# Moving the low parts of combined weight blocks from GpSimd to VectorE, with a new order of VectorE's and ScalarE's work

**Profiler page.** How to read it: one execution, slowest core, us unless ns; L and a number is a source line. 1 busy time by engine, 2 the same in 40 slices (tenths; PEclk the granted TensorE clock), 3 DMA queues, 4 the chain that set the end, 5 groups by cost and what they waited for, 6 DMA issues and landing times.

```text
span 2010.1 us, 31741 instructions
## 1 busy us (share of the span) xinstructions
PE 1896.7 (94%) x12704; PEld 1788.6 (89%) x12704; DVE 1301.8 (65%) x1981; ACT 639.6 (32%) x901; POOL 304.2 (15%) x256
## 2 busy tenths in 40 slices
PE   6999978989999999999999999999996999999998
PEld 4998757889999999998799799799796999999998
DVE  5977657787847756766565565565567466575666
ACT  2325633232212212223332332332335334243342
POOL 0001010000000000000000010010004376393750
PEclk8999989989999999999999999999998999999999
DMA  8521044315334543323122122122111132222221
GB/s 286 165 66 42 2 147 132 98 50 167 126 105 126 164 129 101 115 85 108 53 83 85 53 83 85 53 83 85 53 53 42 36 91 74 83 77 91 76 69 69
DMA packets 213677, 185.46 MB, mean 92 GB/s; under 512 B 10993, under 2 KB 198833, under 8 KB 213553
## 3 DMA queue, kind: packets, MB, share of 16 engines
q1 hardware_dynamic: 209632, 172.27, 27.6%
q0 software_dynamic: 3616, 11.29, 1.7%
q10 hardware_dynamic: 305, 0.10, 0.0%
HBM read 176.42 MB, written 7.21 MB: 91 GB/s over the span
## 4 chain that ended last, share of the span: by engine, by line
PE 80%; DVE 14%; ACT 2%; issue 2%; DMA 1%; POOL 0%; DVEq 0%; SPq 0%; ACTq 0%; POOLq 0%
PE acc L668 49%; PE acc L1206 4%; PE mix L1121 4%; PE acc L1121 4%; PE acc L1237 2%; PE acc L1253 2%; DVE w_lo L2384 2%; PE acc L705 1%; DVE gs_lo L2394 1%; PE mix L1226 1%; DVE gate_up L2389 1%; PE mix L752 1%; PE mix L884 1%; PE mix L1206 1%; DVE tbuf L1992 1%
## 5 line engine op out<-in xcount | busy, mean ns | idle before, releaser
L668 PE MATMUL acc<-h_hi,w_hi 128*128 128x320 f32 x1504 | 350.0, 314 | 21.4 <-ACTq L1653 8.6
L668 PE MATMUL acc<-h_lo,w_hi 128*128 128x320 f32 x1504 | 346.6, 312 | 3.3 <-DVE h_lo L1942 2.1
L668 PE MATMUL acc<-h_hi,w_lo 128*128 128x320 f32 x1504 | 345.5, 311 | 0.0
L1315 ACT ACTIVATE w_hi<-raw 128x2048 fp32r<-128x2048 f32 x96 | 183.5, 1913 | 473.3 <-PE acc L668 451.9
L1856 DVE TENSOR_TENSOR w_lo<-raw,w_hi 128x2048 fp32r<-128x2048 f32 x96 | 220.0, 2291 | 148.0 <-ACT w_hi L1315 145.0
L668 PEld LDWEIGHTS acc<-h_hi,w_hi 128*128 128x128 f32 x1504 | 252.9, 190 | 26.4 <-issue 23.1
L668 PEld LDWEIGHTS acc<-h_lo,w_hi 128*128 128x128 f32 x1504 | 253.5, 190 | 6.0 <-DVE h_lo L1942 4.2
L668 PEld LDWEIGHTS acc<-h_hi,w_lo 128*128 128x128 f32 x1504 | 254.4, 190 | 0.0
L1966 DVE SCALAR_TENSOR_TENSOR xT<-acc,mod,xT 128x128 f32<-128x128 f32 (+2 forms) x312 | 117.9, 433 | 134.2 <-PE acc L668 131.2
L1992 DVE SCALAR_TENSOR_TENSOR tbuf<-ada_raw,scond,tbuf 128x256 f32<-128x256 f32 x392 | 172.7, 482 | 7.0
L2757 POOL TENSOR_TENSOR w_lo<-s_sum,w_hi 128x512 fp32r<-128x512 f32 x80 | 112.3, 1426 | 49.7 <-ACT w_hi L1600 49.6
(11 more groups left out here) (447 smaller groups left out, 4107.4 us busy)
## 6 DMA issues: line engine op xcount, KB each, us to landing
ada_raw<-in_l_w_ada_dram SPq DMA_DIRECT2D x68, 512.0 KB, 4.7
raw<-in_l_w_in_dram SPq DMA_DIRECT2D x64, 512.0 KB, 4.4
raw<-in_l_w_gate_dram SPq DMA_DIRECT2D x44, 512.0 KB, 4.0
raw<-in_l_w_up_dram SPq DMA_DIRECT2D x44, 512.0 KB, 5.2
raw<-in_l_w_out_dram SPq DMA_DIRECT2D x24, 512.0 KB, 4.5
raw<-in_l_w_down_dram SPq DMA_DIRECT2D x32, 384.0 KB, 3.7
raw<-in_l_w_ada_dram SPq DMA_DIRECT2D x18, 512.0 KB, 4.6
raw<-in_l_w_down_dram SPq DMA_DIRECT2D x16, 512.0 KB, 6.3
```

The lines of the kernel that those rows point to most:

```text
L668: last = mm(acc[:, 2 * r + b, 0:HALF], w[:, k * cols + col:k * cols + col + P], x[:, k, b * HALF:(b + 1) * HALF], start=(k == 0 and n == 0 ...
L1315: act(w_hi[s][:, :], raw[s][:, :], ACT.Copy).then_inc(S[f"w_hi{s}"], ac.up(f"w_hi{s}"))
```

**Starting point.**

- time, median of 3 runs: 2012.81 us (2007.88 to 2016.53)
- the profiled execution's own time: 2011.71 us
- its span in the profile: 2010.1 us
- busy: TensorE, VectorE, ScalarE, GpSimd: 1896.7, 1301.8, 639.6, 304.2 us
- mean granted clock of TensorE over the span: 0.974 of full speed
- the FFN of layer 1, from its first product to the last: about 1526 to 1996 us
- seven products of a panel with no wait among them (84 matmuls, in the chain that ended last): 12.33 us
- from one panel's `combine_last` to the next one's in a chunk (1763.71 to 1777.53): 13.82 us
- a pair of matmuls of 128x320 at full clock, in the timeline: 0.46 us, a new pair every 0.29 us

**Task.**

```python
def swiglu(h, w_gate, w_up, w_down):
    return (jax.nn.silu(h @ w_gate) * (h @ w_up)) @ w_down
...
    def trunk(x, cond, rope_att, rope_ret, caches):
        ...
        for i in range(DEPTH):
            ...
            x = x + g1 * mix
            h = rmsnorm(x, p["norm_ffn"]) * (1.0 + sc2) + sh2
            x = x + g2 * swiglu(h, p["w_gate"], p["w_up"], p["w_down"])
        return rmsnorm(x, final_norm), ctx_out
```

**Patch.** VectorE makes the low parts of `S2`, `S1` and `S3` in one instruction (`sums_low`, 128x1536, with `S2` and `S1` exchanged in `s_sum` so that the three stand side by side), and that of `S4` in another; GpSimd keeps only the four combinations, and starts a panel's once VectorE has made the low part of the `S4` before. In a panel VectorE now makes `both` and the two sums in `quad` (`combine_first`) between other low parts: before it does the low parts of `A22`, of `gs` and of the next panel's `A11`, which stood ahead of it. ScalarE's copy of the first product (`lone_product`) stands earlier in the first combined panel. At the start of the FFN, ScalarE does a small SiLU right after the root, and the last high part of the combined activations (`combined(3)`) comes behind the first panel's SiLU instead of ahead of it.

```diff
--- before.py
+++ after.py
@@ -437,7 +437,7 @@
         quarter = lambda s, m, j: raw_view(s)[:, j * KH:(j + 1) * KH, m * P:(m + 1) * P]
         as_block = lambda a: a.rearrange("p (k n) -> p k n", n=P)
         A11, S2, S1, S3, A12, S4, A22 = range(7)
-        SUMS = (S1, S2, S3, S4)
+        SUMS = (S2, S1, S3, S4)
         RIGHT = [(h_hi[:, 0:KH, LOW], h_lo[:, 0:KH, LOW])] + [(t_hi[:, n, :, :], t_lo[:, n, :, :]) for n in (1, 0, 2)] + [
             (h_hi[:, KH:, LOW], h_lo[:, KH:, LOW]), (h_hi[:, KH:, HIGH], h_lo[:, KH:, HIGH]), (h_hi[:, 0:KH, HIGH], h_lo[:, 0:KH, HIGH])]
         BANK_OF = (0, 1, 2, 3, 0, 2, 3)
@@ -1093,12 +1093,10 @@
                 seven[0] += 1
                 banks, _ = seven_banks(i, r)
                 for q in range(7):
-                    if q in (A11, A12):
-                        eng.wait_ge(S["lo_v"], pe.next("lo_v"))
-                    elif q == A22:
+                    if q == A22:
                         eng.wait_ge(S[f"w_lo{s}"], pe.next(f"w_lo{s}"))
                     else:
-                        eng.wait_ge(S["sums"], 8 * n + 5 + (S2, S1, S3, S4).index(q))
+                        eng.wait_ge(S["lo_v"], 4 * n + {A11: 1, S2: 2, S1: 2, S3: 2, A12: 3, S4: 4}[q])
                     if classic_before:
                         if q in (A11, S1):
                             r_ = r if q == A11 else 1 - r
@@ -1594,7 +1592,7 @@
                 if after:
                     eng.wait_ge(S["prod"], 7 * (after - 1) + q + 1)
                 if q in SUMS:
-                    eng.wait_ge(S["sums"], 8 * seven_at_[l, f] + {S2: 2, S1: 2, S3: 3, S4: 4}[q])
+                    eng.wait_ge(S["sums"], 4 * seven_at_[l, f] + {S2: 2, S1: 1, S3: 3, S4: 4}[q])
                 src = {A11: (0, 0), A12: (0, 1), A22: (1, 1)}.get(q)
                 src = quarter(s, *src) if src else as_block(s_sum[:, SUMS.index(q), :])
                 act(as_block(w_block(w_hi, q)), src, ACT.Copy).then_inc(S["blk_hi"], ac.up("blk_hi"))
@@ -1617,11 +1615,11 @@
                 eng.wait_ge(S["gu32_ready"], ac.next("gu32_ready"))
                 act(gs_hi[:, i, :], gate_up32[:, :], ACT.Copy).then_inc(S["gu_hi"], ac.up("gu_hi"))
 
+            def combined(j):
+                eng.wait_ge(S["t_sum"], ac.next("t_sum", 3))
+                act(t_hi[:, :, j, :], t_sum[:, j % 2, :, :], ACT.Copy).then_inc(S["t_hi"], ac.up("t_hi"))
+
             def modulate_seven(l):
-
-                def combined(j):
-                    eng.wait_ge(S["t_sum"], ac.next("t_sum", 3))
-                    act(t_hi[:, :, j, :], t_sum[:, j % 2, :, :], ACT.Copy).then_inc(S["t_hi"], ac.up("t_hi"))
 
                 for n, k in enumerate(PAIRED):
                     eng.wait_ge(S["normed"], ac.next("normed"))
@@ -1635,10 +1633,10 @@
                     if n in (4, 6):
                         combined((n - 4) // 2)
                 combined(2)
-                combined(3)
 
             def ffn_seven(l):
                 root()
+                act(ada_row[:, 1:2], ones[:, 0:1], ACT.Silu)
                 if l == 0:
                     eng.wait_ge(S["gain_ready"], ac.next("gain_ready"))
                 modulate_seven(l)
@@ -1652,6 +1650,8 @@
                             eng.wait_ge(S[ac.last], ac.ended())
                             eng.sem_inc(S[f"acc_free{r}"], ac.told(f"acc_free{r}"))
                             eng.sem_inc(S["silu_ready"], ac.told("silu_ready"))
+                            if f == 0:
+                                combined(3)
                             tile_of()
                             if f == 0:
                                 gu_high(i)
@@ -1660,10 +1660,11 @@
                             continue
                         if f == PLAIN:
                             block_hi(l, f, A12, 0)
+                            lone_product(tile[0] % 2, i, n)
                             act(h_hi[:, 0:KH, HIGH], t_last[:, :, :], ACT.Copy).then_inc(S["t_hi"], ac.up("t_hi"))
-                            gu_high(i - 1)
                             block_hi(l, f, S4, 0)
                             block_hi(l, f, A22, 0)
+                            gu_high(i - 1)
                         elif i == 0:
                             block_hi(l, f, A12, 0)
                             block_hi(l, f, S4, 0)
@@ -1674,9 +1675,10 @@
                         following = i + 1 < nf
                         if following:
                             block_hi(l, f + 1, A11, n + 1)
-                        lone_product(tile[0] % 2, i, n)
-                        if i and f > PLAIN:
-                            gu_high(i - 1)
+                        if f > PLAIN:
+                            lone_product(tile[0] % 2, i, n)
+                            if i:
+                                gu_high(i - 1)
                         if following:
                             for q in (S2, S1, S3, A12):
                                 block_hi(l, f + 1, q, n + 1)
@@ -2385,6 +2387,14 @@
                 name = f"w_lo{s}" if q == A22 else "lo_v"
                 ins.then_inc(S[name], v.up(name))
 
+            def sums_low(l, f, q, n):
+
+                eng.wait_ge(S["blk_hi"], 7 * seven_at_[l, f] + q + n)
+                one, at = KH * P, SUMS.index(q)
+                cols = slice(q % 4 * one, (q % 4 + n) * one)
+                ins = tt(w_lo[q // 4][:, cols], s_sum[:, at:at + n, :].rearrange("p a n -> p (a n)"), w_hi[q // 4][:, cols].bitcast(f32), ALU.subtract)
+                ins.then_inc(S["lo_v"], v.up("lo_v"))
+
             def gu_made():
                 ins = tt(gate_up32[:, :], quad[:, 0:2, :].rearrange("p a n -> p (a n)"), quad[:, 2:4, :].rearrange("p a n -> p (a n)"), ALU.mult)
                 ins.then_inc(S["gu32_ready"], v.up("gu32_ready"))
@@ -2394,14 +2404,17 @@
                 ins = tt(gs_lo[:, i, :], gate_up32[:, :], gs_hi[:, i, :].bitcast(f32), ALU.subtract)
                 ins.then_inc(S["gu_ready"], v.up("gu_ready"))
 
-            def combine_first(i, n):
+            def combine_first(i, n, between, after):
+
                 banks, _ = seven_banks(i, tile[0] % 2)
                 eng.wait_ge(S["prod"], 7 * n + 2)
                 eng.wait_ge(S["silu2"], 3 * n + 1)
                 tt(both, lone, banks[1], ALU.add).then_inc(S["post"], v.up("post"))
+                between()
                 eng.wait_ge(S["prod"], 7 * n + 3)
                 eng.wait_ge(S["post"], v.made["post"])
                 tt(quad[:, 3, :], both, banks[2], ALU.add).then_inc(S["post"], v.up("post"))
+                after()
                 eng.wait_ge(S["prod"], 7 * n + 4)
                 eng.wait_ge(S["post"], v.made["post"])
                 tt(quad[:, 3, :], quad[:, 3, :], banks[3], ALU.add).then_inc(S["post"], v.up("post"))
@@ -2417,6 +2430,11 @@
                 eng.wait_ge(S["post"], v.made["post"])
                 eng.wait_ge(S["gu_ready"], v.made["gu_ready"])
                 gu_made()
+
+            def last_low():
+                eng.wait_ge(S["t_hi"], v.next("t_hi"))
+                ins = tt(h_lo[:, 0:KH, HIGH], t_last[:, :, :], h_hi[:, 0:KH, HIGH].bitcast(f32), ALU.subtract)
+                ins.then_inc(S["t_lo"], v.up("t_lo"))
 
             def ffn_seven(l):
                 rms(D, split_lo)
@@ -2437,28 +2455,26 @@
                             if f == 0:
                                 gu_low(i)
                                 block_lo(l, PLAIN, A11)
+                                sums_low(l, PLAIN, S2, 3)
                             continue
                         if f == PLAIN:
                             block_lo(l, f, A12)
-                            eng.wait_ge(S["t_hi"], v.next("t_hi"))
-                            ins = tt(h_lo[:, 0:KH, HIGH], t_last[:, :, :], h_hi[:, 0:KH, HIGH].bitcast(f32), ALU.subtract)
-                            ins.then_inc(S["t_lo"], v.up("t_lo"))
+                            combine_first(i, n, last_low, lambda: sums_low(l, f, S4, 1))
+                            block_lo(l, f, A22)
                             gu_low(i - 1)
-                            block_lo(l, f, A22)
                         elif i == 0:
                             block_lo(l, f, A12)
+                            sums_low(l, f, S4, 1)
                             block_lo(l, f, A22)
+                            combine_first(i, n, lambda: None, lambda: None)
                         else:
                             combine_last(i - 1, n - 1)
-                            block_lo(l, f, A22)
                             seven_gu(n - 1)
-                        following = i + 1 < nf
-                        if following:
+                            sums_low(l, f, S4, 1)
+                            combine_first(i, n, lambda: gu_low(i - 1), lambda: block_lo(l, f, A22))
+                        if i + 1 < nf:
                             block_lo(l, f + 1, A11)
-                        if i and f > PLAIN:
-                            gu_low(i - 1)
-                        combine_first(i, n)
```

(17 more changed lines are left out.)

**Effect.** The kernel now needs 1.4% less time.

The changed kernel takes 1984.55 us (median of 4 runs, 1982.62 to 1985.97) against 2013.95 us for the kernel before, run beside it. The ratio is 0.9858 with a 95% interval of 0.9833 to 0.9882, so about 29 us are gone.

What follows compares the result with a forecast made beforehand. It took TensorE as the limit where the change acts. Gains of 14.5 us in the panels and 6.8 + 2.5 us at the FFN's start sum to 23.8 us, giving 1989 us, 8 times in 10 between 1982 and 1999.

Steps and rivals of the forecast that it cites:

- the two places: TensorE loses time waiting for VectorE's first addition in 13 panels (16.9 us) and idling before the FFN's second panel (8.58 us).
- the order that it named: In a panel, VectorE's first addition (`both`) comes right behind the second product, so TensorE's panel waits should go; gain 14.5 us.
- The start: FFN start: SiLU no longer behind GpSimd or a table load, 6.8 us less idling; 2.5 us more because the clock holds.
- The panels: Panels with TensorE waiting 16.9 us for VectorE's first addition: the new order leaves 2.4 us of it, gain 14.5 us.
- The price for VectorE: Four more low parts a panel, about 2.8 us; VectorE's panel comes to 9 to 12 us, under 12.33 of seven products.
- VectorE should get much of that back: In a panel, GpSimd loses 5.51 us of work; VectorE's low parts, 1.79 us beside GpSimd, should speed up, offsetting about 2.8 us.
- The way to the other side: Subtractions stay at 1.79 us, VectorE's 15.3 us panel sets the pace of some 16 panels; about 2026 us; slower given 0.03.

**Why the prediction was right.**

The prediction said 1989 us (1982 to 1999), faster; measured were 1984.55 us, a ratio of 0.9858 (0.9833 to 0.9882). The direction and the two places held, and the order that it named is enough by itself; one term of the sum was too small. It forecast a gain of 23.8 us, where 29.4 were measured, so that the time came out near the lower end of the range.

**Main cause.** Before, TensorE waited in 13 panels, 16.9 us in all, for VectorE's first addition of products, which the program has it await before the fifth product. The addition was late for two reasons together: it stood behind low parts that were needed only later, and those ran at about half speed, as GpSimd, with low parts of its own to make, worked beside them for 13.6 us of a panel of 13.8 (1436 ns for a subtraction of 128x512; 844 after, with GpSimd busy for 6.5 us). The change took away both. A panel in a chunk went from between 13.7 and 14.0 us to 12.3 us, that is seven products without a pause, and the part of the kernel that holds these panels became 19.9 us shorter. With the new order alone and the low parts back on GpSimd the kernel took 1983.3 us, with the low parts on VectorE and the old order 1986.7 us, with neither 2002.7 us: either is enough. And with the low parts on VectorE and the old order, spare subtractions on GpSimd, which nothing waited for, brought the waits back and the time to 2013.0 us.

**A way that was not tried.** The section on the kernel before says that the fifth product goes into a bank that the first addition must have read. It does not: by `BANK_OF` and `combine_first` the product goes on in bank 0, which ScalarE's copy of the first product (L1605 before) reads; the addition (L2401) reads that copy and bank 1. In a panel before:

```profile
1766.07 0.42 ACT L1605 ACTIVATE h<-mix 128x320 f32<-128x320 f32 x1
...
1770.41 0.30 PE L1121 MATMUL mix<-t_lo,w_hi 128*128 128x320 f32 x1
...
1771.35 0.47 DVE L2401 TENSOR_TENSOR h<-h,mix 128x320 f32<-128x320 f32 x1
1771.93 0.49 DVE L2404 TENSOR_TENSOR quad<-h,mix 128x320 f32<-128x320 f32 x1
1771.97 0.38 PE L1121 MATMUL mix<-h_hi,w_hi 128*128 128x320 f32 x1 [1.26 <-DVE h L2401]
```

The copy had ended at 1766.49, 4 us before TensorE was ready for the fifth product at about 1770.56. Had the product waited for the copy alone, the sixth, whose bank the second addition (L2404) does read, would have been due 12 matmuls or 1.76 us later, at about 1772.3, and that addition ended at 1772.42. By this estimate, from the rows of one panel, a weaker wait alone would have taken away nearly all of such a wait of TensorE. No run shows it.

**The start, predicted as 6.8 + 2.5 us.** It was 8.58 - 1.65 = 6.9 us of waiting less, and 16.86 - 14.31 = 2.55 us because the matmuls behind it ran at the full clock. Right in both sizes. The reason given, that SiLU no longer stands behind GpSimd, held only for the last high part: SiLU still came behind the third, which waited for GpSimd, and in a run with that one moved too (beside two other edits) the wait fell from 1.65 to 0.64 us. With only the start put back, this stage grew by 9.1 us; with only the start changed, it shrank by 11.0. The small SiLU takes a table load of 1.28 us off this path. Without it, in the one execution profiled, the second panel was 1.43 us later and at the lower clock, and the stage 4.5 us longer; the median of 1988.2 us is not clear of noise.

**The panels, predicted as 14.5 us.** This is the mis-sized term: 19.9 us. Two things made it. The prediction left 2.4 us of waiting, where 0.7 us stayed. And it took the shown waits, 16.9 us in all, for their cost. In the timeline before, one shown as 1.26 us has 1.56 us from the start of the last matmul ahead of it (1770.41) to that of the next (1771.97), where 0.15 us is the rule: 1.41 us lost. Matmuls of 0.30 us start every 0.15 us, so they overlap, and the wait shown counts only from the end of the last one. Four waits in a chunk, shown as 4.9 us, made it 6.2 us longer than the 73.9 us that it takes without them.

**The price for VectorE, predicted as 9 to 12 us a panel.** Its instructions of a panel add up to 9.9 us after and to 10.4 us before (by the profile's busy time, which leaves out overlaps, 9.4 and 10.0): with four more low parts it works less long, as the others got faster. "VectorE should get much of that back" held, and too weakly: the prediction booked the move as a price alone and gave the whole gain to the order, while the move would have removed the waits by itself.

**The way to the other side, 2026 us with 15.3 us of VectorE's work in a panel,** did not come, but it is real. Its own condition, subtractions that stay slow beside GpSimd, was set up by spare work on GpSimd in the changed kernel: subtractions of 128x512 took up to 1.79 us, panels 14.8 us and the kernel 2006.9 us, still under the kernel before. With spare work on VectorE that made a panel 15.8 us, the kernel took 2031.8 us. The edge is nearer than the prediction's 9 to 12 us of work in a panel of 12.33 suggested: half of that spare work already made panels of 13.9 us and 2000.4 us.

Not settled: why some executions reach this stage some microseconds later than others; the change leaves the stages before it alone.

**What to carry to other kernels.**

Before moving elementwise work away from a loaded engine, look at what its neighbour's work costs that engine beside it: here VectorE took over 5.5 us of GpSimd's work a panel and was busy for less time in it than before. Work that another engine waits for belongs right behind what it needs; low parts with a panel of slack go between. Look also whether the wait names the reader of the bank, or something later. Price a pause of TensorE by the distance between the matmuls around it and by the clock that follows, not only by the wait that is shown.

**What the runs showed of the hardware that was not expected.**

VectorE's subtractions with both inputs in SBUF and GpSimd's work slow each other. A subtraction of 128x512 took 0.69 us with GpSimd idle and 1.78 us between back-to-back instructions of GpSimd; GpSimd's own 128x512 took 1.3 us alone and 1.75 us beside VectorE. Additions with one input in PSUM stayed at 0.47 to 0.49 us either way. The Trainium skill, page "SBUF — State Buffer", section "SBUF: two separate sides", says that a VectorE instruction with two SBUF inputs and a GpSimd instruction that reads SBUF exclude each other for the whole instruction; by that rule the trace nearly agrees, on both engines: in a panel before, VectorE and GpSimd each start one such instruction every 1.5 to 1.85 us, where without the other VectorE starts a subtraction of 128x512 every 0.6 us and GpSimd one every 1.26 us.

TensorE held its full clock of 2.4 GHz behind a pause of 1.65 us in the changed kernel. Without the small SiLU, in the one execution profiled, it came back from a pause of 3.08 us at 1.2 GHz, a pair of matmuls taking 0.73 us in place of 0.46; that drop cost 2.8 us, about twice the added pause of 1.43 us.
